# TensorE's expert program without its turn loop, and a shorter hand-over between the up and the down product

**Profiler page.** How to read it: one execution, slowest core, us unless ns; L and a number is a source line. 1 busy time by engine, 2 the same in 40 slices (tenths; PEclk the granted TensorE clock), 3 DMA queues, 4 the chain that set the end, 5 groups by cost and what they waited for, 6 DMA issues and landing times. The chain is left out here.

```text
span 1828.5 us, 38251 instructions
## 1 busy us (share of the span) xinstructions
PE 1746.4 (96%) x16545; PEld 991.7 (54%) x16546; DVE 746.0 (41%) x1503; ACT 308.8 (17%) x639; POOL 62.7 (3%) x55
## 2 busy tenths in 40 slices
PE   8999999989989989998998999999999999999998
PEld 6755654434434434443453444788545569964454
DVE  1865412212212121221212122666677767747765
ACT  2223211100010110101011011333221022222201
POOL 0000000000000000000000000351000000000000
PEclk9999999989989998998999999999999999999999
DMA  9957899999999999989999998734256753126462
GB/s 376 386 222 307 355 414 429 428 427 430 429 428 428 429 429 428 429 351 383 416 428 429 429 428 353 203 127 185 94 198 193 255 206 139 47 92 224 150 199 94
DMA packets 106675, 566.82 MB, mean 310 GB/s; under 512 B 19624, under 2 KB 42893, under 8 KB 80781
## 3 DMA queue, kind: packets, MB, share of 16 engines
q1 hardware_dynamic: 105588, 562.93, 77.2%
q10 hardware_dynamic: 922, 1.36, 0.2%
HBM read 553.78 MB, written 2.10 MB: 304 GB/s over the span
## 5 line engine op out<-in xcount | busy, mean ns | idle before, releaser
L1520 PE MATMUL ps<-ring,xs 128*32 128x256 f32 x8448 | 487.4, 387 | 39.1 <-issue 39.1
L1520 PEld LDWEIGHTS ps<-ring,xs 128*32 128x32 f32 x8448 | 278.6, 112 | 250.0 <-issue 77.2
L1577 PE MATMUL ps<-ring,actT 128*32 128x512 f32 x2072 | 229.1, 594 | 0.0
L1643 DVE TENSOR_SCALAR hT<-ps 128x512 f32<-128x512 f32 x33 | 22.8, 692 | 483.6 <-PE ps L1520 483.6
L2559 PE MATMUL ps<-ring 128*128 128x512 f32 x448 | 193.1, 593 | 1.1 <-DVE early_consts L2946 1.1
L2559 PEld LDWEIGHTS ps<-ring 128*128 128x128 f32 x448 | 108.6, 243 | 84.9 <-issue 61.0
L1577 PEld LDWEIGHTS ps<-ring,actT 128*32 128x32 f32 x2072 | 64.1, 110 | 162.7 <-issue 135.8
L1645 DVE TENSOR_SCALAR hT<-ps 128x512 f32<-128x512 f32 x33 | 22.8, 692 | 262.1 <-PE ps L1520 262.1
L2534 PE MATMUL ps<-ring,hT 128*128 128x512 f32 x192 | 84.8, 593 | 0.0
L2916 DVE TENSOR_TENSOR ring<-ring 128x2048 f32<-128x2048 f32 x32 | 72.6, 2286 | 13.5 <-PE ps L2534 7.7
L1531 PE MATMUL ps<-y,selT 64*128 64x512 f32 x272 | 67.6, 615 | 0.7 <-ACT y L1617 0.7
(11 more groups left out here) (516 smaller groups left out, 1942.5 us busy)
## 6 DMA issues: line engine op xcount, KB each, us to landing
ring<-in_w_gate SPq DMA_DIRECT2D x64, 2048.0 KB, 20.9
ring<-in_w_up SPq DMA_DIRECT2D x64, 2048.0 KB, 19.2
ring<-in_w_down SPq DMA_DIRECT2D x62, 2048.0 KB, 20.4
ring<-in_mlp_w SPq DMA_DIRECT2D x16, 2048.0 KB, 8.7
ring<-in_mlp_w SPq DMA_DIRECT2D x32, 1024.0 KB, 6.3
ring<-in_w_mod SPq DMA_DIRECT2D x8, 2048.0 KB, 12.4
ring<-in_odd_w_in SPq DMA_DIRECT2D x6, 2048.0 KB, 13.3
ring<-in_w_mod SPq DMA_DIRECT2D x16, 512.0 KB, 10.9
```

Of the source, the lines that this page charges most:

```text
L1520: mm = pe.matmul(group_columns(ps[TILE * j:TILE * (j + 1), bank, :], g), xs[:, c, TILE * g:TILE * (g + 1)], tile_columns(weights(v, 8 * pa ...
L1577: mm = pe.matmul(ps[at:at + TILE, Y, :], actT[:, f, TILE * g:TILE * (g + 1)], moving, start=(f == 0), stop=(f == C - 1), skip_group_check= ...
L1643: v.tensor_scalar(g, ps[:, G, :], LIMIT, None, ALU.min).then_inc(g_ok, 1)
```

**Timings so far.**

| what | value |
|---|---|
| median of 3 runs | 1827.77 us |
| lowest and highest | 1826.4 and 1829.72 us |
| the profiled execution's own time | 1830.31 us |
| its span, first to last instruction | 1828.5 us |
| TensorE matmul busy | 1746.4 us, 96% of the span |
| VectorE busy | 746.0 us, 41% |
| ScalarE busy | 308.8 us, 17% |
| moved by DMA | 566.82 MB |

**Reference program.**

```
def expert_block(args):
    xb, e = args
    g = jnp.minimum(xb @ w_gate[e] + b_gate[e], SWIGLU_LIMIT)
    u = jnp.clip(xb @ w_up[e] + b_up[e], -SWIGLU_LIMIT, SWIGLU_LIMIT)
    act = g * jax.nn.sigmoid(SWIGLU_ALPHA * g) * (u + 1)
    return act @ w_down[e] + b_down[e]
...
y_pairs = ys[dest] * pair_gate[:, None]
return jnp.zeros_like(h).at[pair_tok].add(y_pairs)
```

**Patch.** TensorE's turn loop goes: one straight program for all 32 experts, each still with its own loop over its passes, and waits for weights count to constants. The selection is turned in bank Y in place of bank G, and waits for the previous copy out of Y in place of `g_ok`. `combine` waits for `u_ok` and `now_ok` between its first and second token tile, the biases follow it at once, the one-column matmul goes, and the wait for ACT's copy of the selection stands behind the biases. On DVE the gate is multiplied by its sigmoid ahead of the wait for the up product, and the last operation adds one to the up sum and multiplies.

```diff
-            def arrived(v, turn, k):
+            def arrived(v, k):
                 q, times = expert_part(v, k)
-                pe.wait_ge(m.part_in[q], turn * (16 * 6 * TURN_EXPERTS // PARTS) + 16 * times)
+                pe.wait_ge(m.part_in[q], 16 * times)
...
-            def combine(stop, done):
+            def combine(stop, done, free=None):
                 for i in range(QT):
+                    if i and free is not None:
+                        pe.wait_ge(u_ok, free)
+                        pe.wait_ge(now_ok, free)
                     for half in range(2):
...
-                expand(U, 1, v, turn)
-                pe.wait_ge(g_ok, i + 1)
+                expand(U, 1, v)
+                pe.wait_ge(y_sb, i + 1)
                 pe.wait_ge(selg_ok, i + 1)
                 for j in range(QT):
-                    mm = pe.transpose(ps[:, G, j * P:(j + 1) * P], selg[:, j, :, :].rearrange("p a n -> p (a n)"), ident)
+                    mm = pe.transpose(ps[:, Y, j * P:(j + 1) * P], selg[:, j, :, :].rearrange("p a n -> p (a n)"), ident)
                 mm.then_inc(selt_ps, 1)
-                pe.wait_ge(y_sb, i + 1)
                 pe.wait_ge(selT_sb, i + 1)
-                combine(False, comb_ps)
-                pe.wait_ge(u_ok, i + 1)
-                pe.wait_ge(now_ok, i + 1)
+                combine(False, comb_ps, i + 1)
+                biases(((0, G), (1, U)))
                 pe.wait_ge(selT_sb, i + 2)
-                pe.matmul(ps[0:SLOTS, G, 0:1], now[0:EXPERTS, :], m.brows[0:EXPERTS, 0:1], start=True, stop=True, skip_group_check=True)
-                biases(((0, G), (1, U)))
                 pe.wait_ge(actT_sb, i + 1)
...
-            alone = EXPERTS % TURN_EXPERTS
-            for v in range(alone):
-                expert(v, 0, 0 if v == 0 else first_of(pe, v), first_of(pe, v + 1))
-            with pe.Fori(0, EXPERTS // TURN_EXPERTS) as turn:
-                for v in range(alone, alone + TURN_EXPERTS):
-                    first = first_pass(pe, bass.ds(turn * TURN_EXPERTS + v, 1), v)
-                    expert(v, turn, first, first_pass(pe, bass.ds(turn * TURN_EXPERTS + (v + 1), 1)))
+            for e in range(EXPERTS):
+                expert(e, 0 if e == 0 else first_of(pe, e), first_of(pe, e + 1))
...
-                act.copy(selT[:].rearrange("p i n -> p (i n)"), ps[:, G, 0:QT * P]).then_inc(selT_sb, 1)
+                act.copy(selT[:].rearrange("p i n -> p (i n)"), ps[:, Y, 0:QT * P]).then_inc(selT_sb, 1)
...
                 v.tensor_scalar(g, ps[:, G, :], LIMIT, None, ALU.min).then_inc(g_ok, 1)
+                v.wait_ge(sig_ok, i + 1)
+                v.tensor_tensor(g, g, sig, ALU.mult).then_inc(act_mul, 1)
                 v.wait_ge(w_free, i * 5 + 4)
                 v.tensor_scalar(u, ps[:, U, :], -LIMIT, LIMIT, ALU.max, ALU.min).then_inc(u_ok, 1)
                 v.wait_ge(u_ok, i + 1)
-                v.scalar_tensor_tensor(u, u, 1.0, g, ALU.add, ALU.mult).then_inc(act_mul, 1)
                 v.wait_ge(act_mul, i + 1)
-                v.wait_ge(sig_ok, i + 1)
-                v.tensor_tensor(g, u, sig, ALU.mult).then_inc(act_ok, 1)
+                v.scalar_tensor_tensor(g, u, 1.0, g, ALU.add, ALU.mult).then_inc(act_ok, 1)
```

More of the change, by code:

```diff
@@ L1512, in weights, with expand @@
                 return part_rows(m, q)[:, n % 4, :]
-            def expand(bank, part, v, turn):
+            def expand(bank, part, v):
                 for c in range(C):
                     if c % 4 == 0:
-                        arrived(v, turn, 2 * part + c // 4)
+                        arrived(v, 2 * part + c // 4)
                     for g in range(2):
@@ L1539, in _, with one_pass @@
             biases(((0, G), (1, U)))
-            def one_pass(i, v, turn, extra):
+            def one_pass(i, v, extra):
                 pe.wait_ge(xs_sb, i + 1)
-                expand(G, 0, v, turn)
+                expand(G, 0, v)
                 pe.wait_ge(sel_ok, i + 1)
                 gather_tiles(pe, m, TURN).then_inc(x_ps, 1)
-                expand(U, 1, v, turn)
-                pe.wait_ge(g_ok, i + 1)
+                expand(U, 1, v)
+                pe.wait_ge(y_sb, i + 1)
                 pe.wait_ge(selg_ok, i + 1)
                 for j in range(QT):
-                    mm = pe.transpose(ps[:, G, j * P:(j + 1) * P], selg[:, j, :, :].rearrange("p a n -> p (a n)"), ident)
+                    mm = pe.transpose(ps[:, Y, j * P:(j + 1) * P], selg[:, j, :, :].rearrange("p a n -> p (a n)"), ident)
                 mm.then_inc(selt_ps, 1)
-                pe.wait_ge(y_sb, i + 1)
                 pe.wait_ge(selT_sb, i + 1)
-                combine(False, comb_ps)
-                pe.wait_ge(u_ok, i + 1)
-                pe.wait_ge(now_ok, i + 1)
+                combine(False, comb_ps, i + 1)
+                biases(((0, G), (1, U)))
                 pe.wait_ge(selT_sb, i + 2)
-                pe.matmul(ps[0:SLOTS, G, 0:1], now[0:EXPERTS, :], m.brows[0:EXPERTS, 0:1], start=True, stop=True, skip_group_check=True)
-                biases(((0, G), (1, U)))
                 pe.wait_ge(actT_sb, i + 1)
@@ L1565, in one_pass @@
                     elif f % 4 == 0:
-                        arrived(v, turn, 4 + f // 4)
+                        arrived(v, 4 + f // 4)
                     for half in range(2):
@@ L1582, in one_pass, with expert @@
                         mm.then_inc(w_free, 1)
-            def expert(v, turn, first, end):
+            def expert(v, first, end):
                 with pe.Fori(first, end) as i:
-                    one_pass(i, v, turn, v == EXTRA[0])
-            alone = EXPERTS % TURN_EXPERTS
-            for v in range(alone):
-                expert(v, 0, 0 if v == 0 else first_of(pe, v), first_of(pe, v + 1))
-            with pe.Fori(0, EXPERTS // TURN_EXPERTS) as turn:
-                for v in range(alone, alone + TURN_EXPERTS):
-                    first = first_pass(pe, bass.ds(turn * TURN_EXPERTS + v, 1), v)
-                    expert(v, turn, first, first_pass(pe, bass.ds(turn * TURN_EXPERTS + (v + 1), 1)))
+                    one_pass(i, v, v == EXTRA[0])
+            for e in range(EXPERTS):
+                expert(e, 0 if e == 0 else first_of(pe, e), first_of(pe, e + 1))
             pe.wait_ge(y_sb, n + 1)
```

**Outcome.** Change in run time: -1.2%.

The changed kernel takes 1805.54 us in the median of 4 runs (1805.03 to 1808.51), the kernel before 1828.34 us in 4 runs (1826.4 to 1829.72). The ratio is 0.9879, 95% interval 0.9862 to 0.9897: 22.8 us less. Forecast were 18.9 us less and a range of 1802 to 1817.

What follows compares the result with a forecast made beforehand. TensorE was taken to bound the expert stage, one microsecond per expert above the weights. The stage ending 22.4 us earlier, less 3.5 us lateness in the next, gave 18.9 us less: 1809 us, range 1802 to 1817.

Steps and rivals of the forecast that it cites:

- TensorE's 81.6 us: Expert stage: 24.1 us from the hand-over plus 57.5 from five loop jumps; weights were to limit the stage's gain to 22.4.
- the hand-over alone is enough: Expert stage: with loop stops left, TensorE ends at 1119.6, before the weights' 1121.3; both halves failing had chance 0.03.
- Stock: Expert stage: weight parts loaded ahead, about 36 us at expert 2, used up at 4 us per expert.
- Hand-over: From combine to the down product: biases cover ACT's copy of the selection, 0.73 us less per pass, 24.1 us in all.
- the 4.5 us of the one gap: Weight queue at 860 to 870 us: transfer time lost with the ring full, expected back as an earlier last landing.
- the next stage gave back: Start of the next stage: small loads queued behind four 2 MB loads arrive late, costing 3.5 us, ends 0 and 9.
- the rate falls to half after 1119: Queue at the stage's end: spare transfer room, argued against the rival of 9 us lateness, 1814.5 us, chance 0.07.
- the rival's loss: Expert stage: waits for weights drop TensorE's clock to half, costing 5 us at the end, 1814 us; chance 0.10.
- The slower rival: Steps between experts: unfetched straight-line code stops TensorE at each of 31 steps, stage 275 us longer, 2103 us; chance 0.05.

**Why the prediction was right.**

*What binds.* The step that carried the forecast, that TensorE's 81.6 us are cut off by the weights after some 23, is shown: the written-out program alone runs into the weights, the changed kernel comes to its last part 0.8 us after the landing, and without half of the weights the rest comes out. That the hand-over alone is enough as well came true by another step than the one forecast. TensorE's end was put at 1119.6, a little before the weights' 1121.3; it came at 1121.0, and the last part of that run landed at 1111.5, which, with the 7.0 us of the changed kernel behind it, would have ended the stage at about 1118.5.

*Stock.* It was said to last until near expert 10 and, refilled by the doubled expert, for six or seven more. In the trace of the changed kernel passes are 25.8 us up to the tenth expert, 28 to 31 us from there, 25.8 again from the second pass of the doubled expert on for seven more, and then the weights' pace to the end.

*Hand-over.* 0.73 us per pass were worked out, 0.80 measured, and the waits put into `combine` and ahead of the transposes cost nothing.

*Sizes that were off.* The last landing was put at 1114.6, by taking back the 4.5 us of the one gap; it came at 1107.9. The part k = 3 of expert 3 landed 1.7 us earlier, and the 170 parts behind it took 842.1 us in place of the 847.1 worked out, 4.95 us each and not 4.98. The term that was too small is what the queue had lost before. It did not run short once: the trace of the kernel before has a second stretch, around the first pass of the doubled expert, in which SP issued nothing from 772.7 to 802.5 us (windows):

```profile
790.00:795.00 5.00, 4.47 (x52) 1.39 (x54) 2.77 (x10) 0.37 (x1) 0.00 (x0) 1.00 0.53 226
795.00:800.00 5.00, 5.00 (x64) 1.86 (x60) 0.00 (x0) 0.96 (x2) 0.00 (x0) 1.00 0.53 226
800.00:805.00 5.00, 5.00 (x100) 2.99 (x92) 0.00 (x0) 0.91 (x1) 0.00 (x0) 1.00 0.49 138
```

By these shares 7.2 us are lost there, counted as the prediction counts; by the landings less. Each load's issue and its time to landing give the steps from part to part, with a median of 4.85 us in both kernels. The kernel before has one step of 9.9 us (865.8 to 875.8, the gap that was counted) and ten of 6.1 to 6.4, one of them at 804 to 810; the changed kernel has none above 5.8. So some longer steps went as well; what made them longer stays open. With one half of the change alone the 170 parts took 844 us.

Opposite to it, the next stage gave back 4.4 us where I took 3.5, and not for the reason given. The small loads were late because SP's issue of the three took 12.87 us: the last was issued at 1125.5 and landed 7.5 us later, at 1133.0, and the reader waited 2.05 us. The half clock behind this wait, 1.7 us, was in no term. The argument that the rate falls to half after 1119 does not fit the trace of before either: from 1119 to 1143 us it is 320 GB/s in the mean. Together: 6.7 us more, 0.3 us later in the tail, 0.9 us more given back, hence 5.5 us more off the span than the 18.9, and 3.9 us more off the median.

*The clock.* In the expert stage it held but for one fall. Around 700 us TensorE waits for weights at full clock, around 615 us the clock falls (windows; busy us, then the clock), and the matmuls behind the wait are slower:

```profile
700.00:705.00 5.00, 3.91 (x76) 2.20 (x72) 0.00 (x0) 0.00 (x0) 0.00 (x0) 1.00 1.02 436
...
612.00:620.00 8.00, 6.58 (x92) 3.67 (x96) 0.69 (x1) 0.44 (x1) 0.00 (x0) 0.79 1.01 430
...
613.42 5.35 PE L1520 MATMUL ps<-ring,xs 128*32 128x256 f32 x64 [1.97 <-DMA ring<-in_w_gate]
```

The 64 matmuls take 5.35 us in place of 3.66, and the next pass is back at the weights' pace. The second fall, at 1133 us in the next stage, also follows a wait of about 2 us (2.05); the 41 waits ahead of line 1520 are 1.1 us long in the mean. So the rival's loss came in small, 1.7 us at a time. The page of the Trainium skill "TensorE: Matmul & The Clock Gate", section "Loop structure matters more than you think", has a loop that waits 8 us for a transfer ahead of each matmul run cold. That case did not come about here: the longest wait for weights in the stage is 2.0 us. The prediction, which held the rule of the Trainium skill against gaps of 1 to 1.5 us, left out the length of its wait.

*The slower rival.* No stop for "issue" is left in the expert loop of the changed kernel; reaching new code in a straight line cost nothing beside a full queue.

**What to carry to other kernels.**

Price each of the two resources that run side by side over the whole stage, and read the stock between them (here the 18.4 us between the last landing and its use): that, with what the transfers lost while the queue was short, and not the stall removed, is what the change can bring. Where two edits feed on the same stock, test each alone before keeping both; here either came within some 2 us of both, and the traces say which of the two resources ended the stage each time. And once the stage ends with its transfers, look at what stands next in the same queue: the order of the following stage's loads was worth 4.3 to 4.7 us.

**What was not expected.**

With some nine parts on their way (46.0 us to landing, at 4.95 us each), issuing itself stalls: one issue of SP, that of a load of 512 KB (the next stage's first 2 MB are issued as 1.5 and 0.5), took 18.77 us and the three small ones 12.87, where in the kernel before the same issues took 1.09 and 2.03; what SP wanted to issue behind them came late too. And the kernel before was so near its weights' pace (28.95 us per expert against 29.7, which is six parts of 4.95) that replacing six turns by three, with no other change, is worth nearly as much as all of the change.
